# One 384-column product of TensorE behind each of the first seven output pieces of a hybrid decoder layer

**Profiler page.** The page is one execution under the profiler, slowest core; times in us unless marked ns, Lnnn a source line. Parts: engine busy times, 40 slices in busy tenths (PEclk is TensorE's granted clock), DMA queues, the critical chain, the costliest instruction groups (busy, mean ns, idle before and its releaser), DMA issues.

```text
span 261.6 us, 4537 instructions; the slowest of 8 cores (256.8 to 261.6 us)
## 1 busy us (share of the span) xinstructions
PE 224.1 (86%) x1882; PEld 133.5 (51%) x1882; DVE 60.2 (23%) x130; ACT 57.9 (22%) x137; POOL 32.7 (13%) x82
## 2 busy tenths in 40 slices
PE   5699999994689999869999999994799989787664
PEld 2264476751134444545877667941667666364310
DVE  1350070050031000734525244360000001033100
ACT  3550150111015000625337633010010001500000
POOL 7405489300000000000000060000000000000000
PEclk9979999997559999999999999799599999999967
DMA  5999999999999999999899999999999999999970
GB/s 143 257 302 326 323 316 328 333 327 329 314 340 318 327 334 331 319 333 311 280 242 306 328 311 322 329 346 334 348 339 311 331 343 347 345 334 317 331 273 28
DMA packets 26892, 80.81 MB, mean 309 GB/s; under 512 B 3472, under 2 KB 7912, under 8 KB 26873
## 3 DMA queue, kind: packets, MB, share of 16 engines
q1 hardware_dynamic: 26873, 80.54, 95.2%
HBM read 80.39 MB, written 0.13 MB: 308 GB/s over the span
## 4 chain that ended last, share of the span: by engine, by line
PE 51%; DMA 40%; ACT 3%; DVE 2%; SPq 2%; issue 1%; ACTq 0%; DVEq 0%
DMA raw<-in_w_mem_kv 15%; DMA raw<-in_w_in 12%; PE ps L703 12%; PE ps L708 8%; PE ps L672 7%; DMA raw<-in_w_out 6%; PE ps L692 6%; PE ps L698 6%; DMA raw<-in_w_branch 4%; PE ps L625 3%; DMA loga<-in_nsa_k_norm 3%; PE ps L881 2%; PE ps L984 1%; PE ps L904 1%; ACT share_d L1015 1%
## 5 line engine op out<-in xcount | busy, mean ns | idle before, releaser
L672 PE MATMUL ps<-raw,xo 128*32 128x256 f32 x512 | 38.9, 412 | 15.5 <-DMA raw<-in_w_in 15.3
L708 PE MATMUL ps<-xt,raw 128*128 128x256 f32 x128 | 31.7, 404 | 2.7 <-DMA raw<-in_w_mem_kv 2.7
L703 PE MATMUL ps<-raw,xt 128*128 128x512 f32 x64 | 30.9, 645 | 0.8 <-DMA raw<-in_w_in 0.8
L708 PEld LDWEIGHTS ps<-xt,raw 128*128 128x128 f32 x128 | 25.1, 201 | 10.0 <-issue 6.5
L672 PEld LDWEIGHTS ps<-raw,xo 128*32 128x32 f32 x512 | 12.7, 112 | 33.1 <-DMA raw<-in_w_in 22.0
L703 PEld LDWEIGHTS ps<-raw,xt 128*128 128x128 f32 x64 | 13.1, 208 | 17.6 <-issue 17.6
L692 PE MATMUL ps<-xt,raw 128*128 128x256 f32 x64 | 16.0, 392 | 0.0
L1638 POOL TENSOR_TENSOR share_d<-kgo,gexp 128x640 f32<-128x640 f32 x1 | 1.7, 1685 | 104.0 <-ACT gexp L1015 104.0
L698 PE MATMUL ps<-raw,xt 128*128 128x512 f32 x32 | 14.6, 616 | 0.0
L1289 DVE TENSOR_REDUCE ssk<-squares 128x4 f32<-128x256 f32 (+1 forms) x5 | 2.6, 523 | 48.8 <-ACT vs L1060 20.3
L692 PEld LDWEIGHTS ps<-xt,raw 128*128 128x128 f32 x64 | 11.5, 189 | 2.8 <-issue 1.6
(11 more groups left out here) (256 smaller groups left out, 272.7 us busy)
## 6 DMA issues: line engine op xcount, KB each, us to landing
raw<-in_w_in SPq DMA_DIRECT2D x76, 512.0 KB, 19.1
raw<-in_w_branch SPq DMA_DIRECT2D x24, 512.0 KB, 13.6
raw<-in_w_mem_kv SPq DMA_DIRECT2D x8, 1024.0 KB, 20.5
raw<-in_w_in SPq DMA_DIRECT2D x8, 536.0 KB, 18.3
raw<-in_w_in SPq DMA_DIRECT2D x8, 520.0 KB, 16.6
raw<-in_w_out SPq DMA_DIRECT2D x8, 512.0 KB, 14.9
raw<-in_w_cmp_v SPq DMA_DIRECT2D x4, 512.0 KB, 15.5
raw<-in_w_cmp_k SPq DMA_DIRECT2D x4, 512.0 KB, 8.6
```

The source lines that it names most:

```text
L672: ins = pe.matmul(bank[j * TO:(j + 1) * TO, 0:OC], st, w[:, c + j * OC:c + (j + 1) * OC], start=first, stop=last, skip_group_check=True)
L703: ins = pe.matmul(tall_bank(6 * t + b), xt[:, s, t * P:(t + 1) * P], w[:, b * NCOL:(b + 1) * NCOL], start=first, stop=last)
L708: ins = pe.matmul(o, w[:, m * P:(m + 1) * P], xt[:, s, :], start=first and m % 2 == 0, stop=last, skip_group_check=True)
```

**Old kernel.**

- median of 3 runs: 264.68 us (264.2 to 265.77)
- profiled execution, its own time: 263.62 us
- its span on the slowest core (4): 261.6 us
- spans of cores 0 to 7: 259.9, 260.0, 256.8, 260.0, 261.6, 258.0, 259.5, 261.4 us
- mean granted TensorE clock of cores 0 to 7: 0.929, 0.928, 0.918, 0.936, 0.926, 0.941, 0.939, 0.927
- TensorE matmuls busy: 224.1 us (86%)
- mean HBM read rate over the span: 308 GB/s

**Task.**

```python
def hybrid_layer(x, mem, positions, ...):
    xn = rms_norm(x, norm_gain)
    proj = xn @ w_in
    ...                                   # y_a (GLA), y_b (sparse), y_m (memory attention)
    branches = jnp.stack([y_a, y_b, y_m], axis=2)
    z = jnp.einsum('bscw,cwd->bscd', branches, w_branch)
    g = jax.nn.sigmoid(merge.reshape(B, S, N_BRANCH, D_MODEL))
    mixed = jnp.sum(g * z, axis=2)
    return x + mixed @ w_out
```

**Modification.** Behind the last instruction of each of the output pieces 0 to 6, and after that piece's signal, TensorE does one product of the identity (128 x 128, float32) with itself repeated three times, 384 columns. It goes to PSUM bank 0, which nothing else uses at that point, and waits for nothing. `warm_up` gets two parameters for it, the number of blocks of 128 columns and the bank; its calls at the start stay as they were.

```diff
-            def warm_up(times):
+            def warm_up(times, blocks_=4, bank=OUT_BANK):
 
                 for _ in range(times):
-                    pe.matmul(ps[:, OUT_BANK, :].rearrange("p (c n) -> p c n", c=4), ident[:, :],
-                              ident[:, :].unsqueeze(1).broadcast_to([P, 4, P]), start=True, stop=True)
+                    pe.matmul(ps[:, bank, 0:blocks_ * P].rearrange("p (c n) -> p c n", c=blocks_), ident[:, :],
+                              ident[:, :].unsqueeze(1).broadcast_to([P, blocks_, P]), start=True, stop=True)
...
                 ins.then_inc(piece_done.sem, 1)
+                if job == "out" and not last:
+                    warm_up(1, 3, 0)
```

**Outcome.** About level: a run takes 0.47% more time than it did.

The changed kernel takes 266.04 us, the median of 22 runs (264.11 to 270.74), against 264.74 us for the kernel before in as many runs (263.51 to 266.28). The ratio is 1.0047, with a 95% interval of 1.0026 to 1.0068: some 1.2 us slower. Three runs of the changed kernel that stand apart (268.81, 269.78 and 270.74 us) are left out of the ratio. The profiled execution took 264.71 us, with a span of 262.9 us on its slowest core, 2.

What follows compares the result with a forecast made beforehand. Bound by the last w_out transfers, on some cores by TensorE at its lower clock; the change removes nothing and adds seven products: 264.68 + 0.25 = about 264.9 us, range 264.0 to 266.5 us.

Steps and rivals of the forecast that it cites:

- the likeliest case: Output job: clock stays up, core 4's last piece waits 0.1 to 0.4 us; total 0.25 us slower; within 0.5% 0.62.
- the price of a product: Behind output pieces: 384 columns estimated at 0.65 us at full clock, 1.3 us at half; piece plus product 1.29 us.
- What bounds the kernel: Output job: last transfers of w_out, arriving 1.25 to 1.28 us apart, and on some cores TensorE at its lower clock.
- the sum: Whole kernel, set by the slowest core: 264.68 + 0.25 = about 264.9 us.
- The clock in the likeliest case: Output job: if products keep the clock up, core 7 gains 0.44 + 0.25 = 0.7 us and core 4 nothing.
- The other side: Output job: clock falls anyway, piece with product 2.4 us, two such end 1.5 us later, 266.2 us; over 0.5% slower 0.30.
- the thin stretch ahead of the first product: Before the first product: TensorE little busy, so the clock falls all the same; 0.69 us busy of 246 to 248 us.

**Why the prediction held, and which of its steps missed.**

The forecast was 264.9 us (264.0 to 266.5) with 0.62 on a change within 0.5%. The measured time is 266.04 us, and the ratio 1.0047 (1.0026 to 1.0068): inside the range, but slower by a clear 1.2 us where the likeliest case said 0.25 us. That it still lies within 0.5% is in part luck: the interval reaches past 0.5%, and the likeliest case had both the price of a product and the clock wrong.

**Main cause.** Each unread product makes TensorE's slot for one piece of w_out and its product 1.41 us at the full clock and 2.6 us at half, against 1.27 us between arrivals, so the engine has no idle time left in the output job. On about half of the cores the clock falls to half for a spell at the job's start (core 1: about 245.7 to 249.1 us), and nothing wins that back: in the trace after, the job takes 10.5 to 10.7 us on the four cores without a fall and 12.1 us on the four with one, and the slowest core is one of those. Before, falls were hidden: a piece alone takes 1.08 us at half, still less than an arrival, and the job took 9.0 to 10.9 us. The step of the arrivals is read on core 3 before, where TensorE waits for each of the last pieces (1.26 us between these two, 1.27 us to the next at 255.83 us):

```profile
253.30 0.64 PE L672 MATMUL ps<-raw,acct 128*32 128x256 f32 x8 [0.60 <-DMA raw<-in_w_out]
254.56 0.64 PE L672 MATMUL ps<-raw,acct 128*32 128x256 f32 x8 [0.63 <-DMA raw<-in_w_out]
```

On a second chip, where the kernel before takes 264.12 us, three variants were measured. With two more products in idle gaps ahead of the job, no core's clock fell in it, and the kernel took 264.06 us. With products of 256 columns in place of 384 it took 264.17 us. With products of 384 columns behind pieces 3 to 6 alone it took 265.38 us, and in the trace only the five cores whose clock fell are long. So the loss needs both parts, a slot longer than an arrival and a fall under it; with either one taken away the kernel was level with before. The lower clock far ahead of the job is not the cause: the trace of the changed kernel has 0.84 to 0.93 between 80 and 100 us and that of the kernel before 1.00, but the variant of 265.38 us has 1.00 there too, and the loss with it. What is still open: the changed kernel was not run on that second chip, the variant with 256 columns had falls on two cores and not on four, and each trace is one execution.

| output job, first piece to end of last, in the traces | no fall of the clock | with falls | kernel against before |
|---|---|---|---|
| before | 9.0 us (one core) | 9.5 to 10.9 us | |
| seven products of 384 columns | 10.5 to 10.7 us | 12.1 us | 1.0047 |
| seven of 256 columns | 9.0 to 10.6 us | 10.6 and 11.3 us | 1.0002 |
| four of 384, behind pieces 3 to 6 | 9.1 to 10.2 us | 11.6 to 12.9 us | 1.0053 |
| seven of 384, and two ahead | 10.5 to 11.0 us | none fell | 0.9994 |

**What bounds the kernel: right.** The prediction said that the last transfers of w_out set the end of the kernel before, so that time is left between the pieces. One reading was slightly off: on the slowest core the clock fell at about 250.4 us, not 250.7 us, and was back at about 257.2 us; the sum does not use it. With three products behind the first three pieces, TensorE waited 2.35 us for the next piece, and the kernel was not slower (263.51 us).

**The price of a product: missed by 0.2 us.** It was put at 0.65 us, which made piece plus product level with the arrivals (1.29 against 1.25 to 1.28 us). It took 0.84 us, and the slot 1.41 us. The streaming was sized right: 128 columns less took 0.21 us off the product (0.84 to 0.63 us), so 384 columns are 0.63 us. What was left out is a fixed part of 0.84 - 0.63 = 0.21 us, that is 0.105 us for each of its two instructions. The likely place is the weights, as each instruction has a weight load of the identity of its own, with a row of 188 ns, and not all of it may hide; no run shows it by itself. The Trainium skill, page "TensorE: Matmul & The Clock Gate", section "LDWEIGHTS (loading the stationary operand)", puts a load at its columns over 1.2 GHz, 107 ns for 128. The 105 ns per instruction at the full clock agree with it; the row of 188 ns is longer, and so is the fixed part at half clock (1.57 us for 384 columns less 3 x 0.42 us, 0.155 us per instruction), and there the measurements decide.

**The clock in the likeliest case: missed.** It was taken that the products would keep the clock up. They did so for the later falls: before, the clock fell within or just ahead of the job on seven of eight cores, on some as late as 250 to 254 us; after, it fell on four, and no later than 248.1 us. These early falls they could not stop, as the idle time lies ahead of them: on core 2, whose job starts at 247.23 us, TensorE was busy 0.28 and 0.44 us in the microseconds from 245 and 246 us, and the clock fell about 0.8 us into the job with the engine already full. With two products in those idle gaps (0.83 and 0.71 us busy on the slowest core) it stayed up on all eight cores of the profiled execution. These two microseconds do not decide alone: with the seven products only, TensorE was busy for 0.49 us of the two that end where the job starts on core 2, whose clock fell, and for 0.48 us on core 0, whose clock stayed up. The Trainium skill, page "TensorE: Matmul & The Clock Gate", section "HAM oscillation — how this bites in real kernels", tells of waits for DMA between bursts of matmuls after which the next burst starts at the lower clock. This trace agrees on cores 1 and 5, where the first output piece already took 1.08 and 0.99 us; here the idle time is several short waits, the longest of them 1.01 us for VectorE, and on core 2 the fall came only 0.85 us into the burst. After the fall the products did what was supposed: the last piece and the turn ran at the full clock on every core (0.64 and 0.44 us), where before they ran at half on most (1.08 and 0.69 us). That gain is real, and smaller than what the long slots and the fall under them took together.

**The other side: right in mechanism, its size in part by luck.** The prediction's strongest way to slower was this one: the clock falls from the thin stretch ahead of the first product, a piece with its product takes 2.4 us, two such pieces cost 1.5 us, and the kernel ends at 266.2 us. Measured were 2.6 us a slot, 12.06 - 10.52 = 1.54 us between a core with a fall and one without, and 266.04 us. But the 1.5 us were reckoned against the arrivals, and the 1.54 us stand on top of a job of 10.52 us that is itself longer than the 9.0 us without products. This case should have been the likeliest case: as said, seven of eight cores fell to half within or just ahead of the job before the change.

**What to carry to other kernels.**

Work that only keeps TensorE's clock up is free only if a step with it stays shorter than the arrivals at half clock or leaves idle time somewhere to win the fall back; price it by a measured pair back to back, at both clocks, and not by its columns alone. Put it into the idle time ahead of the stretch that is to be fast, since products inside that stretch come too late to stop the fall and are then paid at half speed. And where the slowest of eight cores sets the time, an event that hits half of the cores is the normal case, not the tail. All three are drawn from this one kernel.

**What the hardware showed beyond that.**

- A fall hits some cores and not others under the same program. In the profile of the changed kernel the clock fell on four cores of eight at the start of the output job, between 245.7 and 248.1 us, and stayed up on the four others. All four that fell had waited for a transfer (0.51 to 0.92 us) ahead of the last piece of the memory branch; of the other four only core 7 had (0.58 us). On core 2 the clock was at half from about 248.1 to 251.5 us. On another chip three cores were at half for longer, core 5 until about 257.5 us in a job that began at 251.27 us.
- Chips differ. The one on which the changed kernel was run again took 269.33 us for the kernel before, the others 264.12 and 264.74 us. In its long dense stages whole windows have a granted clock of 0.81 while TensorE is busy throughout, and the trace of the changed kernel in the first comparison has such windows too. Core 5 of the slower chip, then cores 5 and 6 of the first comparison:

```profile
200.00:210.00 10.00, 10.00 (x48) 7.16 (x48) 0.00 (x0) 0.00 (x0) 0.00 (x0) 0.81 1.02 336
...
200.00:210.00 10.00, 10.00 (x52) 7.24 (x48) 0.00 (x0) 0.00 (x0) 0.00 (x0) 0.81 0.98 345
...
200.00:210.00 10.00, 9.56 (x59) 6.46 (x57) 0.00 (x0) 0.00 (x0) 0.00 (x0) 1.00 1.00 338
```

The Trainium skill, page "TensorE: Matmul & The Clock Gate", section "Seeing it yourself", tells of a peak-current limit that takes a whole die to 13/16 of the clock, 0.81, once three of its cores run dense matmuls. The number agrees; the whole die does not, as cores 4 and 5 were at 0.81 and cores 6 and 7 of the same die at 1.00 from 200 to 210 us, with TensorE busy for 9.4 us or more on all four. The chip that took 264.12 us for the kernel before shows 1.00 between 80 and 100 us, where the slower one shows 0.81 to 0.93, so a comparison of absolute times across chips would have hidden an effect of 0.5%.
- The last pieces of w_out still arrive 1.25 to 1.27 us apart when hardly anything is moved any more. On core 3 before they come at 253.30, 254.56 and 255.83 us, and the core moves 127, 78 and 12 GB/s in the three microseconds from 253 us: 217 KB in all, less than half of one piece of 512 KB. So most of their bytes had come before, and a small rest decides when a piece is there.
